# Dots that read the tokens' rows from PSUM in every step, and probabilities turned in halves

**Profiler page.** One profiled execution on the slowest core, in us unless ns is written; L12 is line 12 of the kernel. 1 busy time (PEld: TensorE's weight loads), 2 busy tenths in 40 slices (PEclk: granted clock), 3 DMA queues, 4 the chain that ended last, 5 costly groups with the idle time before them and its releaser, 6 DMA issues.

```text
span 3724.9 us, 41227 instructions
## 1 busy us (share of the span) xinstructions
PE 2603.0 (70%) x14180; PEld 2154.2 (58%) x14180; DVE 2224.6 (60%) x5046; ACT 1622.3 (44%) x1841; POOL 2136.5 (57%) x2063
## 2 busy tenths in 40 slices
PE   6999964686996665677886756878876744444445
PEld 4468654565865654566756645757756644343444
DVE  5252267676656666777665666866566574556542
ACT  1121133554544444555554444655444443344434
POOL 1000055676776566677765566776665566666664
PEclk9999987777998887888988877879988867666667
DMA  5113498899999999999999999999999999999997
GB/s 180 52 71 110 125 348 324 319 345 346 402 409 392 363 355 347 348 346 383 409 409 369 356 356 350 342 346 391 409 382 362 344 342 343 352 340 346 340 348 293
DMA packets 341766, 1219.35 MB, mean 327 GB/s; under 512 B 37875, under 2 KB 47092, under 8 KB 341173
## 3 DMA queue, kind: packets, MB, share of 16 engines
q0 software_dynamic: 294912, 1073.87, 76.9%
q1 hardware_dynamic: 34980, 118.92, 8.7%
q10 hardware_dynamic: 11664, 23.92, 1.7%
HBM read 1204.25 MB, written 12.32 MB: 327 GB/s over the span
## 4 chain that ended last, share of the span: by engine, by line
PE 37%; another core or an unknown queue 21%; ACT 12%; issue 11%; POOL 7%; DVE 6%; DMA 4%; DVEq 2%; SPq 0%; ACTq 0%
PE acc L724 17%; ACT av L1302 9%; POOL rows L351 4%; PE mB L649 4%; POOL rows L360 3%; DMA rows<-in_peer_v,ids_peer 2%; PE fA L550 2%; DVE rows L1043 2%; PE fA L592 2%; PE mB L568 2%; PE fB L389 1%; DMA rows<-in_peer_u,ids_peer 1%; PE fB L604 1%; PE fA L615 1%
## 5 line engine op out<-in xcount | busy, mean ns | idle before, releaser
L724 PE MATMUL acc<-ident,av 128*128 128x128 f32 x8192 | 1305.8, 319 | 1019.8 <-ACT av L1302 579.4
L724 PEld LDWEIGHTS acc<-ident,av 128*128 128x128 f32 x8192 | 1137.3, 166 | 1199.5 <-ACT av L1302 649.2
L1302 ACT ACTIVATE av<-rows,coef 128x1024 f32<-128x1024 f32 x1024 | 1155.3, 1145 | 1353.9 <-remote 697.5
L351 POOL DMA_INDIRECT rows<-in_peer_u,ids_peer x1024 | 1077.5, 1052 | 731.0 <-DVE ids_peer L1023 312.3
L360 POOL DMA_INDIRECT rows<-in_peer_v,ids_peer x1024 | 1041.2, 1017 | 697.7 <-ACT av L1302 398.7
L1043 DVE CUSTOM_DVE_ANT_0 rows<-rows,fB 128x1024 f32<-128x1024 f32 x538 | 647.6, 1215 | 383.2 <-DMA rows<-in_peer_u,ids_peer 339.0
L1043 DVE CUSTOM_DVE_ANT_0 rows<-rows,hh 128x1024 f32<-128x1024 f32 x486 | 582.8, 1219 | 147.4 <-DMA rows<-in_peer_u,ids_peer 122.4
L649 PE MATMUL mB<-hT_g,wring 128*128 128x256 f32 x1024 | 245.6, 395 | 1.1 <-ACT hT_g L1264 1.1
L592 PE MATMUL fA<-hT_g,wring 128*128 128x256 f32 x1024 | 240.2, 388 | 4.4 <-issue 4.2
L649 PEld LDWEIGHTS mB<-hT_g,wring 128*128 128x128 f32 x1024 | 202.2, 203 | 28.1 <-ACT hT_g L1264 1.4
L592 PEld LDWEIGHTS fA<-hT_g,wring 128*128 128x128 f32 x1024 | 196.0, 196 | 32.8 <-issue 7.1
(11 more groups left out here) (201 smaller groups left out, 2339.1 us busy)
## 6 DMA issues: line engine op xcount, KB each, us to landing
wring<-in_wstream SPq DMA_DIRECT2D x192, 512.0 KB
rows<-in_peer_u,ids_peer POOLq DMA_INDIRECT x1024
rows<-in_peer_v,ids_peer POOLq DMA_INDIRECT x1024
hT_spill<-rows ACTq DMA_DIRECT2D x1, 4096.0 KB
wring<-in_wstream SPq DMA_DIRECT2D x16, 256.0 KB
hT_g<-hT_spill ACTq DMA_DIRECT2D x4, 1024.0 KB
out_h<-ybuf ACTq DMA_DIRECT2D x8, 512.0 KB
hT_g<-in_x SPq DMA_DIRECT2D x6, 512.0 KB, 4.3
```

Source lines behind the costliest of these rows:

```text
L351: pool.indirect_dma_start(u_rows[:, ring(g, i, NU), :], None, peer_u, bass.IndirectOffsetOnAxis(ap=ids_peer[:, t, s:s + 1], axis=0)).then_ ...
L724: last = mm(acc[:, tok(k)], av[:, i % NAV, tok(k)], ident[:, :], is_transpose=True, start=i % SLOTS == 0 and k % 4 == 0, stop=i % SLOTS == ...
L1302: s.activation(av[:, i % NAV, :], v_rows[:, ring(g, i, NV), :], ACT.Copy, scale=coef[:, b, i % BATCH:i % BATCH + 1]).then_inc(scaled, 1)
```

**Timings so far.**

| what | value |
|---|---|
| median of three runs | 3738.94 us (3728.44 to 3741.44) |
| the profiled execution | 3726.7 us, its span 3724.9 us |
| busy: TensorE matmul / VectorE / ScalarE / GpSimd | 70% / 60% / 44% / 57% |
| share of the DMA queue of the gathers | 76.9% of 16 engines' span |
| moved | 1219.35 MB, mean 327 GB/s |

**Task.**

```python
def attend(blk):                      # a block of 128 queries
    qn, qr = blk
    s = einsum('bqhd,bkhd->bhqk', qn, k_nope) + einsum('bqhr,bkr->bhqk', qr, k_rope)
    p = softmax(s, axis=-1)
    return einsum('bhqk,bkhd->bqhd', p, v)
...
m = g[:, :, 0, :] * y_a + g[:, :, 1, :] * y_f
h = layer_norm(DN_ALPHA * h + (m @ w_out + b_out), ln1_g, ln1_b)
...
def run(blk):                         # peer: xc 128 tokens, ec their 128 experts, gc the gates
    xc, ec, gc = blk
    u = take(w_u, ec, axis=0)
    h = einsum('cd,ced->ce', xc, u)   # the dots
    a = gelu(h) * gc
    return einsum('ce,ced->cd', a, take(w_v, ec, axis=0))
h = layer_norm(DN_ALPHA * h + peer(h), ln2_g, ln2_b)
```

**Modification.**

- fB holds the tokens' rows in every step: it is filled once per tile, at its first slot, and every dot reads it.
- In the first group the transposed probabilities still go through fB whole. In the later ones they are turned in two halves of 512 columns, one after the other through the bank m1, with a copy to SBUF after each.
- The product with V goes to 64 columns of m0 (later groups) and is normalised head by head instead of once for eight heads. The turned outputs go through 256 columns of m0 in two parts.
- Gates, output projection and the second tile's first norm use fA and mB instead of fA and fB.
- LEAD is 32 instead of 40. The steps of the gates and of all after them come 10 later; some of the retrieval's steps are spaced closer.

```diff
-LEAD = 40
+LEAD = 32
-M0, M_PERIOD = 85, 6
-O0 = 133
-L0 = 149
-K0, K_PERIOD = 161, 4
+M0, M_PERIOD = 95, 6
+O0 = 143
+L0 = 159
+K0, K_PERIOD = 171, 4
...
+        front_banks = (fA[:, 0:512], fA[:, 512:1024], m0, m1)
+        q_ps_at, first_pv, pv_at = m0[:, 0:GROUP], m1[:, 0:VD], m0[:, GROUP:GROUP + VD]
...
-                    if m == a + 6:
-                        pe.wait_ge(probs_sb, g * TILES * H + u + 1)
...
-                        for k in range(TT):
-                            last = tr(fB[:, tok(k)], probs[:, tok(k)])
-                        last.then_inc(probsT_ps, 1)
+                    n = g * TILES * H + u
+                    if m == a + 7:
+                        pe.wait_ge(probs_sb, n + 1)
+                        if positive(n):
+                            pe.wait_ge(probsT_sb, 2 * n)
+                        if g == 0:
+                            for k in range(TT):
+                                last = tr(fB[:, tok(k)], probs[:, tok(k)])
+                            last.then_inc(probsT_ps, 2)
+                        else:
+                            for k in range(TT // 2):
+                                last = tr(m1[:, tok(k)], probs[:, tok(k)])
+                            last.then_inc(probsT_ps, 1)
+                    if m == a + 9 and g > 0:
+                        pe.wait_ge(probsT_sb, 2 * n + 1)
+                        for k in range(TT // 2):
+                            last = tr(m1[:, tok(k)], probs[:, tok(k + TT // 2)])
+                        last.then_inc(probsT_ps, 1)
+                    if m == a + 12:
+                        pe.wait_ge(probsT_sb, 2 * n + 2)
+                        if positive(n):
+                            pe.wait_ge(o_done, n)
...
                         for k in range(TT):
-                            last = mm(m1[:, h * VD:(h + 1) * VD], probsT[:, tok(k)], V[:, k, h * VD:(h + 1) * VD],
+                            last = mm(pv_at if g > 0 else first_pv, probsT[:, tok(k)], V[:, k, h * VD:(h + 1) * VD],
                                       start=k == 0, stop=k == TT - 1)
...
-                    if m == a + 7:
-                        dve.wait_ge(probsT_ps, g * TILES * H + u + 1)
...
-                        v.tensor_copy(probsT, fB[:, :]).then_inc(probsT_sb, 1)
+                    if m == a + 8:
+                        dve.wait_ge(probsT_ps, 2 * n + (2 if g == 0 else 1))
...
+                        if g == 0:
+                            v.tensor_copy(probsT, fB[:, :]).then_inc(probsT_sb, 2)
+                        else:
+                            v.tensor_copy(probsT[:, 0:512], m1[:, :]).then_inc(probsT_sb, 1)
+                    if m == a + 10 and g > 0:
+                        dve.wait_ge(probsT_ps, 2 * n + 2)
+                        v.tensor_copy(probsT[:, 512:1024], m1[:, :]).then_inc(probsT_sb, 1)
+                    if m == a + 13:
+                        dve.wait_ge(pv_ps, n + 1)
...
+                        v.reciprocal(rrow[:, qt, h:h + 1], rowsum[:, qt, h:h + 1])
+                        dve.drain()
+                        v.tensor_scalar(o_sb[:, h * VD:(h + 1) * VD], pv_at if g > 0 else first_pv, rrow[:, qt, h:h + 1], None,
                                         ALU.mult).then_inc(o_done, 1)
...
-            def dot(g, m, i):
-                in_ps = m >= PS0 or g + 1 == GROUPS
...
+            def dot(g, i):
                 g, i = slot_of(g, i)
                 t = i // SLOTS
                 dve.wait_ge(u_in[ring(g, i, NU)], landed(g, i, NU))
-                if in_ps and (i % SLOTS == 0 or again):
-                    dve.wait_ge(h1T_sb, h1_copied)
+                if i % SLOTS == 0:
+                    if g == 0:
+                        dve.wait_ge(h1T_sb, TILES)
                     dve.drain()
                     v.tensor_copy(fB[:, :], h1_peer[:, t, :])
                     dve.drain()
-                h1 = fB[:, :] if in_ps else h1_peer[:, t, :]
...
-                v.tensor_tensor_reduce(out=row, in0=row, in1=h1, scale=1.0, scalar=0.0, op0=ALU.mult,
+                v.tensor_tensor_reduce(out=row, in0=row, in1=fB[:, :], scale=1.0, scalar=0.0, op0=ALU.mult,
                                        op1=ALU.add, accum_out=dots[:, b, i % BATCH:i % BATCH + 1]).then_inc(u_free, 1)
```

More of the change, by code:

```diff
@@ L71 @@
 FIRST_LISTS = [spread(K0 + a, gap, 3) for a, gap in
-               ((8, 1), (14, 1), (25, 2), (33, 2), (45, 2), (53, 2), (66, 2), (73, 2))]
+               ((8, 1), (14, 1), (25, 2), (33, 2), (45, 2), (53, 2), (64, 2), (71, 2))]
 FIRST_ALONE = spread(K0 + 11, 1, 4)
-FIRST_IDS = [spread(K0 + a, gap, 4) for a, gap in ((19, 1), (38, 1), (58, 2), (79, 2))]
+FIRST_IDS = [spread(K0 + a, gap, 4) for a, gap in ((19, 1), (38, 1), (58, 1), (77, 1))]
 US0, VS0 = K0 + 17, K0 + 27
[L76 to L79, removed]
+T_LISTS = [spread(T0 + T_PERIOD * h, 1, 3) for h in range(2)] + [spread(a, 2, 3) for a in (198, 207, 218, 230, 238, 245)]
+T_IDS = [spread(T0 + T_PERIOD + 3, 1, 4)] + [spread(a, 2, 4) for a in (214, 236)] + [spread(250, 1, 4)]
+R_LISTS = [spread(a, 3, 3) for a in (8, 26, 44, 62, 80, 104, 120, 134)]
+R_IDS = [spread(a, 2, 4) for a in (35, 71, 113, 143)]
 for lists, ids, due in ((FIRST_LISTS, FIRST_IDS, US0 + TOPK), (T_LISTS, T_IDS, HAND0), (R_LISTS, R_IDS, HAND1)):
@@ L529, in front @@
                                 pe.wait_ge(s_sb, g * 2 * PH)
+                        if g > 0 and h > 2:
+                            pe.wait_ge(o_done, g * TILES * H + h - 2)
                         o = (h % 4) * P
                         for k in range(2):
-                            last = mm(m0[:, 0:GROUP], wring[:, (c0 + k) % NW, o:o + P], cqT_g[:, k, :],
+                            last = mm(q_ps_at, wring[:, (c0 + k) % NW, o:o + P], cqT_g[:, k, :],
                                       start=k == 0, stop=k == 1)
@@ L537, in front @@
                             pe.drain().then_inc(w_free, 1)
-                    if m == a + 2:
+                    if m == a + 3:
                         if qt == 0:
@@ new lines, in front @@
+                    if m == a + 9 and g > 0:
[7 more added lines that the diff above has]
+                            pe.wait_ge(o_done, n)
+                        if g > 0:
+                            pe.wait_ge(q_nope, g * H + min(u + 3, H))
+                            pe.wait_ge(q_rope, g * H + min(u + 3, H))
+                            if h == 0:
+                                pe.wait_ge(oT_sb, 2 * (g * TILES + qt))
+                        for k in range(TT):
+                            last = mm(pv_at if g > 0 else first_pv, probsT[:, tok(k)], V[:, k, h * VD:(h + 1) * VD],
@@ L569, in front @@
                                       start=k == 0, stop=k == TT - 1)
                         last.then_inc(pv_ps, 1)
[L571 to L577, removed]
+                    for part in range(2):
+                        if h == H - 1 and m == a + 14 + part:
+                            pe.wait_ge(o_done, n + 1)
+                            if positive(2 * (g * TILES + qt) + part):
+                                pe.wait_ge(oT_sb, 2 * (g * TILES + qt) + part)
+                            for c in range(2):
+                                last = tr(m0[:, tok(c)], o_sb[:, tok(2 * part + c)])
+                            last.then_inc(oT_ps, 1)
@@ L579, in front @@
                 for dc in range(KD):
                     a = M0 + M_PERIOD * dc
-                    gb, yb = banks[dc % 2], banks[2 + dc % 2]
+                    gb, yb = front_banks[dc % 2], front_banks[2 + dc % 2]
                     for j in range(2):
@@ L585, in front @@
                                 pe.wait_ge(hT_in, 16 + 16 * (g + 1))
-                                pe.wait_ge(probsT_sb, (g + 1) * TILES * H)
+                                pe.wait_ge(probsT_sb, 2 * (g + 1) * TILES * H)
                             if j == 0:
@@ L597, in front @@
                             pe.wait_ge(yT_in, 16 * (g + 1))
-                            pe.wait_ge(oT_sb, (g + 1) * TILES)
+                            pe.wait_ge(oT_sb, 2 * (g + 1) * TILES)
+                            if g > 0:
+                                pe.wait_ge(y_read, (g - 1) * TILES + 1)
                         if positive(g * KD + dc - 1):
@@ L614, in front @@
                             for half in range(2):
-                                last = mm(banks[2 * t + half], mT[:, k, tok(t)], w[:, half * 512:(half + 1) * 512],
+                                last = mm(front_banks[2 * t + half], mT[:, k, tok(t)], w[:, half * 512:(half + 1) * 512],
                                           start=k == 0, stop=k == KD - 1)
@@ L623, in front @@
                                 for half in range(2):
-                                    mm(banks[2 * t + half], ones_row, bout_row[:, half * 512:(half + 1) * 512],
+                                    mm(front_banks[2 * t + half], ones_row, bout_row[:, half * 512:(half + 1) * 512],
```

(56 more changed lines are left out.)

10 lines of the change are left out of this document (removed).

**After the run.** Run time went up by 2.2%.

The changed kernel took 3816.42 us (median of 8 runs, 3810.64 to 3824.86), the kernel before beside it 3735.61 us: a ratio of 1.0219, 95% interval 1.0204 to 1.0233, about 81 us slower. The profiled execution had a span of 3809.9 us.

The account below looks back on a forecast made before the run. It took the transfers and the ring of six rows to bound the kernel, about 3.1 us a slot. Quicker gather issue and fewer VectorE waits, 10 to 20 us in all, gave 3724 us, 0.4% less, within 3675 to 3765.

Parts of the forecast that it names:

- the ring of six row buffers: In the slot stream from about 465 us on: transfers and six rows set the pace, about 3.1 us a slot.
- A dot from PSUM is no faster: Dots on VectorE: one from PSUM takes 1215 ns, one from SBUF 1219, so no gain from the dot itself.
- the gathers' issue: On GpSimd, where 486 dots read SBUF: 0.2 us less per issue, 16 us if nothing else fills the turn.
- a row's turn in the ring: In the slot stream: six slots, about 18.6 us, of which 0.2 us less is 1.1%.
- Halves, extra handovers and normalisation by head: In the attention's 48 head tiles: some 20 us of small work on VectorE, most of it hidden.
- The strongest way to a slower end: TensorE waits for each half's copy, 0.5 us per head tile: 24 us more, about 3763 us; slower by over 0.5%: 0.24.
- Ten more steps and LEAD 32: Ten more steps before retrieval and LEAD 32: said to move work without adding any.
- the failed step: On GpSimd: quicker gather issue where dots read SBUF, 0.2 us less, counted within 10 to 20 us for the whole.

**Why the prediction was wrong.**

The main cause of the slowdown is that dots from PSUM let GpSimd issue the gathers back to back. With every dot back in SBUF, and the attention and LEAD left as changed, the changed kernel went from 2.19% slower than the kernel before to 0.42% faster; with every dot left in PSUM and only pauses put between GpSimd's issues (two small writes, each waited for, ahead of every gather: 1.48 us from issue to issue instead of 1.24) it went to 1.62% faster. So the runs of back-to-back issues cost the time, and neither the attention nor a dot's own length does. Whether the PSUM reads add a share of their own is not excluded, as pauses together with SBUF dots were not run. What in the chip makes the other engines pay for a quick issue is not shown. Of the 81 us lost, the dots moved to PSUM make up some 50 (with them back in SBUF up to step 171 the kernel took 3768 us instead of 3816), and LEAD 32 some 24.

- *No engine is full; the transfers and the ring of six row buffers set the pace.* Half right. Little moved in the steps with the gate stage (758 to 779 us with dots from PSUM, from SBUF or with pauses) and in the last group (654 to 660 us). Under the attention and the retrieval they did not set it: with the pauses, steps 0 to 79 took 724 us instead of 799, and steps 160 to 255 851 instead of 932.
- *A dot from PSUM is no faster.* Right: 1214 ns against 1221 with every dot in SBUF.
- *It is the gathers' issue: 0.2 us less where dots read SBUF, worth 10 to 20 us.* This step failed, by its sign. The issue did get quicker, 1052 to 947 ns for u, but the quickening costs: the change of source alone is worth 91 us the other way (3816 us with all dots in PSUM, 3725 with all in SBUF). The prediction took an issue as a serial part of a row's turn in the ring, so that a shorter issue could only shorten the turn, and left out what quick issues do to the other engines. It showed as waiting: in steps 0 to 79 GpSimd waited 47 us for dots before, 175 in the changed kernel and 15 with the pauses. The page before has a sign of it that the sum passed over, 697.5 us of ScalarE's idle time whose end the profile does not name; that wait grew to 778.9 us and vanished with the pauses. Its size is not the price: in the last group it fell from 243 us to none and the group's time stayed (656 and 660 us).
- *Halves, extra handovers and normalisation by head: 20 us of work on VectorE, mostly hidden.* Right as far as it shows. VectorE's busy time grew by 15 us (2224.6 to 2239.3). The kernel with the new attention, but dots from SBUF up to step 171, had a ratio to the kernel before of 1.0074 (1.0046 to 1.0102), the old attention with LEAD 32 alone 1.0061 (1.0042 to 1.0080).
- *The strongest way to a slower end is TensorE waiting for the halves' copies, 3763 us.* It was not this way: with both halves turned in one step, the handovers gone, the kernel took 3830 us, not less than the changed kernel's 3816.
- *Ten more steps and LEAD 32 move work without adding any.* Wrong for LEAD: alone in the kernel before it cost 0.61% (0.42 to 0.80), some 24 us. Eight slots move from the start to the end, where they take 25 us, while the start gets only 19 us shorter; another 19 us were lost in steps 160 to 255 (figures of one execution each), and why was not tried.

On the failed step bears the Trainium skill, "SBUF — State Buffer", section "Who interferes with whom": a VectorE instruction with two SBUF inputs contends with a GpSimd instruction that reads SBUF. The traces are in line with it as to the issue of a u gather, which takes its row numbers from SBUF: 1115 ns with every dot in SBUF against 947 with every dot in PSUM. To free GpSimd of it was nevertheless a loss here.

**What to carry to other kernels.**

A quicker producer is not a gain by itself: ask what its longer bursts do to the engines beside it, and look at waits whose releaser the profile does not name before a sum is built on the named ones. When two things change together (here the source of an operand and the pace of another engine), undo each alone, and with a dose that is not small beside the one in question: a padding of 0.08 us a slot moved nothing and spoke for the wrong theory, one of 0.24 us a gather won some 140 us. Pauses between GpSimd's gathers are cheap to try where other engines wait without a named releaser; here they gained beside other work, and nothing in the last group, which has none beside it.

**What the runs showed of the hardware.**

Not expected: by the records, ScalarE learns late that TensorE has freed a buffer while GpSimd issues gathers back to back. A sum on TensorE frees its buffer by an update of a semaphore, the counter on which ScalarE waits; about four updates in five are recorded. Of these, about 187 of 825 in the changed kernel stand over 3 us behind the end of the last sum that the records show, 162 of 814 in the kernel before, 124 of 818 with every dot in SBUF, and 1 of 810 with pauses between the issues. In the changed kernel the late ones came after a median of 9 issues in a row (less than 0.45 us idle between them), 2.0 us after the last of them ended, the others after 3. Ends of matmuls are modelled in the profile, so the single delays are rough; that they vanish with the pauses is not. Whether it is the release that is held back, or its record and the wait for another reason, is open. How much time the late ones cost is open too: in steps 0 to 79, where the changed kernel lost 46 us, they were about as frequent as before (about 26 of 204 and 31 of 193).

SBUF dots pace GpSimd by accident: from start to start of successive issues, 34% took over 1.4 us with every dot in SBUF, 19% with every dot in PSUM, and the median of the rest was 1.24 to 1.25 us in both.
